# A three-stage model kernel on one core: the router's product by tiles of tokens, norms two tiles ahead, the second pointwise product in three passes

**Trace summary.** How to read it: one execution, slowest core, us unless ns; L and a number is a source line. 1 busy time by engine, 2 the same in 40 slices (tenths; PEclk the granted TensorE clock), 3 DMA queues, 4 the chain that set the end, 5 groups by cost and what they waited for, 6 DMA issues and landing times.

```text
span 2735.8 us, 33041 instructions
## 1 busy us (share of the span) xinstructions
PE 2415.8 (88%) x11662; PEld 1945.1 (71%) x11662; DVE 1992.7 (73%) x2260; ACT 1590.6 (58%) x1883; POOL 522.4 (19%) x428
## 2 busy tenths in 40 slices
PE   5999999789995937999999959997893799999994
PEld 4777788789995816888888847764341688888883
DVE  4656477567766557999999945999315799999993
ACT  4767523344433225888888844554412588888883
POOL 0133200222211001111111006887000111111100
PEclk8999999799997968999999979998997899999997
DMA  3234332557756356999999930102114699999994
GB/s 115 91 121 139 100 93 82 188 174 228 228 193 235 140 223 239 386 395 394 396 397 395 380 127 31 39 24 94 53 77 161 229 386 395 396 396 394 397 381 157
DMA packets 223169, 620.08 MB, mean 227 GB/s; under 512 B 9824, under 2 KB 80992, under 8 KB 223072
## 3 DMA queue, kind: packets, MB, share of 16 engines
q1 hardware_dynamic: 213856, 585.22, 57.2%
q0 software_dynamic: 9216, 33.56, 4.9%
HBM read 543.11 MB, written 75.63 MB: 226 GB/s over the span
## 4 chain that ended last, share of the span: by engine, by line
PE 74%; DVE 15%; ACT 3%; DMA 3%; issue 2%; POOL 2%; SPq 0%; DVEq 0%; POOLq 0%; ACTq 0%
PE ps L2211 39%; PE ps L264 12%; PE ps L2036 8%; PE ps L2343 4%; DVE ps L1839 4%; PE ps L2154 2%; POOL arena L1027 2%; DVE arena L1449 1%; PE ps L2277 1%; PE ps L2176 1%; PE ps L1940 1%; PE ps L411 1%; PE ps L2201 1%; PE ps L2230 1%; DVE idxu L1732 1%
## 5 line engine op out<-in xcount | busy, mean ns | idle before, releaser
L2211 PE MATMUL ps<-expert_high,expert_x_parts 128*128 128x512 f32 x2048 | 568.0, 395 | 15.2 <-DVE expert_x_parts L1770 15.2
L2211 PEld LDWEIGHTS ps<-expert_high,expert_x_parts 128*128 128x128 f32 x2048 | 386.8, 190 | 96.2 <-issue 10.9
L264 PE MATMUL ps<-stream_parts,weight_parts 128*128 128x512 f32 x1536 | 364.7, 395 | 0.1
L1285 ACT ACTIVATE expert_high<-expert_gate 128x1024 fp32r<-128x1024 f32 x272 | 286.2, 1061 | 85.4 <-PE ps L2211 78.3
L264 PEld LDWEIGHTS ps<-stream_parts,weight_parts 128*128 128x128 f32 x1536 | 286.3, 188 | 62.8 <-issue 3.8
L1765 DVE TENSOR_TENSOR expert_gate_low<-expert_gate,expert_high 128x1024 fp32r<-128x1024 f32 x272 | 319.5, 1219 | 15.1 <-ACT expert_high L1285 11.9
L1765 DVE TENSOR_TENSOR expert_up_low<-expert_up,expert_high 128x1024 fp32r<-128x1024 f32 x256 | 295.8, 1219 | 21.3 <-ACT expert_high L1285 21.3
L2036 PE MATMUL ps<-arena 128*128 128x128 f32 (+1 forms) x2464 | 293.8, 283 | 16.6 <-DVE arena L1574 7.7
L2036 PEld LDWEIGHTS ps<-arena 128*128 128x128 f32 x2464 | 289.7, 199 | 21.0 <-DVE arena L1574 9.6
L1285 ACT ACTIVATE expert_high<-expert_up 128x1024 fp32r<-128x1024 f32 x256 | 263.5, 1058 | 55.0 <-PE ps L2211 45.2
L2211 PE MATMUL ps<-expert_high,expert_hidden_parts 128*128 128x512 f32 x1024 | 286.4, 392 | 5.0 <-DVE expert_hidden_parts L1775 5.0
(11 more groups left out here) (235 smaller groups left out, 3500.1 us busy)
## 6 DMA issues: line engine op xcount, KB each, us to landing
expert_gate<-in_w_gate SPq DMA_DIRECT2D x64, 2048.0 KB, 11.3
expert_up<-in_w_up SPq DMA_DIRECT2D x64, 2048.0 KB, 10.2
expert_down<-in_w_down SPq DMA_DIRECT2D x60, 2048.0 KB, 11.2
arena<-nat SPq DMA_DIRECT2D x38, 512.0 KB, 5.8
arena<-in_w_in SPq DMA_DIRECT2D x32, 512.0 KB, 4.8
arena<-qk_t SPq DMA_DIRECT2D x28, 512.0 KB, 7.1
nat<-arena SPq DMA_DIRECT2D x24, 512.0 KB, 3.4
qk_t<-arena SPq DMA_DIRECT2D x16, 512.0 KB, 3.5
```

The costliest lines, as they stand in the source:

```text
L264: last = pe.matmul(out, lhs[:, a_, k, :], rhs(b_, k), start=(k == 0 and n == 0), stop=(k == KT - 1 and n == len(parts) - 1))
L1285: act.activation(HIGH[:, slot_of(kind, e, k), :], RAW[home(kind, e)][:, k, :], ACT.Copy).then_inc(ms["high"], 1)
L2211: last = pe.matmul(ps[:, bank + half_, :], lhs[:, x_, k, :], w_[:, half_ * HALF:(half_ + 1) * HALF], start=(k == 0 and n == 0), stop=(k == ...
```

**Starting point.**

| quantity | value |
| --- | --- |
| time, median of 3 | 2735.08 us |
| the profiled execution's own time | 2737.6 us |
| its span | 2735.8 us |
| busy in the span: TensorE, VectorE, ScalarE, GpSimd | 88%, 73%, 58%, 19% |
| TensorE busy of the 50 us from 0 / from 950 | 19.47 / 29.16 us |
| TensorE busy of the 40 us from 1600 | 13.65 us |
| TensorE busy of the 60 us from 2060 | 18.76 us |
| granted TensorE clock, mean | 0.936 |
| granted clock in those four stretches | 0.76 / 0.78 / 0.58 / 0.70 |

**Computes.**

```python
for i in range(2):
    hn = rms_norm(x, norm_mix[i])
    mix = gated_deltanet_mixer(hn, ...) if i == 0 else conformer_conv_mixer(hn, ...)
    x = x + mix
    x = x + expert_choice_moe(rms_norm(x, norm_ffn[i]), w_router[i], w_gate[i], w_up[i], w_down[i])
return rms_norm(x, final_norm)

def conformer_conv_mixer(hn, w_pw1, b_pw1, dw_w, dw_b, ln_g, ln_b, w_pw2, b_pw2):
    a, gate = jnp.split(hn @ w_pw1 + b_pw1, 2, axis=-1)
    u = centred_depthwise_conv(a * jax.nn.sigmoid(gate), dw_w) + dw_b
    u = jax.nn.silu(layer_norm(u, ln_g, ln_b))
    return u @ w_pw2 + b_pw2

def expert_choice_moe(hn, w_router, w_gate, w_up, w_down):   # 16 experts, 128 tokens each
    probs = jax.nn.softmax(hn @ w_router, axis=-1)
    aff, tok = lax.top_k(probs.transpose(0, 2, 1), 128)
    xin = hn[bidx, tok]
    hid = silu(xin @ w_gate) * (xin @ w_up)                  # per expert
    y = (hid @ w_down) * aff[..., None]
    return jnp.zeros_like(hn).at[bidx, tok].add(y)
```

**Change tried.**

- The load of x is in three parts (tile 0, tiles 1 to 3, tiles 4 to 7) instead of two; at the start, tile 0 and the gain are issued ahead of the constants, and the first projection weights ahead of the masks.
- In norms 0 and 2 VectorE scales two tiles ahead of its subtractions. Parts of the first half of the next product (gates, or the first gate columns of the pointwise product) are issued between the last three transposed tiles.
- In the output stage the first half of tile 0's product stands before the transposes of tile 1, and four of the weight splits on ScalarE stand behind the first square.
- The second pointwise product has its weights and `u` split, and makes three passes; `u` is made ready in stretches of 256, 256 and 512 tokens.
- The router's product is by tiles of tokens, with the tokens stationary and the 16 columns moving, so that its result needs no copy and no transposes; in layer 1 most tiles are issued inside the loop of the second pointwise product.
- The first expert's gate weights in layer 1 are loaded after the second pointwise product instead of before it.
- Small moves: the order of two steps of the top-k loop, a copy of indices ahead of a wait.

The diff, cut to its core:

```diff
-    xs = tiles(160, 2, D)
+    xs, xs_e = tiles(160, 2, D), tiles(186, 2, D)
...
-    def in_parts(pe, out, lhs, rhs):
+    def scaled(n, u):
+        return xs_e[:, u, :] if n == 2 else xs[:, u, :]
+
+    EARLY_KS = ((NT - 3, range(0, 3)), (NT - 2, range(3, 6)), (NT - 1, range(6, KT)))
+
+    def in_parts(pe, out, lhs, rhs, ks=range(KT)):
 
         parts = ((0, 0), (0, 1), (1, 0))
-        for k in range(KT):
+        for k in ks:
...
-    FIRST = 3
+    X_PARTS = ((0, 1), (1, NT // 2), (NT // 2, NT))
+
+    def load_x_part(sp, src, n):
+        lo, hi = X_PARTS[n]
+        sp.dma_start(X[:, lo:hi, :], src[lo * P:hi * P, :].rearrange("(t p) d -> p t d", p=P)).then_inc(s_x[n], 16)
 
     def load_x(sp, src):
-        for n, (lo, hi) in enumerate(((0, FIRST), (FIRST, NT))):
-            sp.dma_start(X[:, lo:hi, :], src[lo * P:hi * P, :].rearrange("(t p) d -> p t d", p=P)).then_inc(s_x[n], 16)
+        for n in range(3):
+            load_x_part(sp, src, n)
...
-        dst = HR[:, 0, :, ds(x * P, P)] if parts else HT[:, :, ds(x * P, P)]
+        dst = HR[:, 0, :, ds(t * P, P)] if parts else (HT_E if n == 3 else HT)[:, :, ds(x * P, P)]
...
+    def norm_act(act, n, lo, hi, transpose):
+
+        for t in range(lo, hi):
+            for part_, (first, _) in enumerate(X_PARTS):
+                if t == first:
+                    act.wait_ge(s_x[part_], {0: 1, 2: 3, 4: 4}[n] * 16)
+            if t < NT:
+                norm_tile(act, n, t)
+            if t >= 2 and transpose:
+                norm_evac(act, n, t - 2, 2 * ((t - 2) % 2) * (2 if n else 1), True)
...
+        for t in range(2):
+            norm_ahead(dve, n, t)
+
+    def norm_ahead(dve, n, t):
+        norm_rstd(dve, n, t)
+        dve.wait_ge(tp_done, t + 1 + before(n, "tp_done"))
+        dve.scalar_tensor_tensor(scaled(n, t % 2), X[:, t, :], rstd[:, ds(t, 1)], gain[:, :], ALU.mult, ALU.mult
+                                 ).then_inc(xs_done, 1)
+
+    def norm_lows(dve, n, lo, hi):
+
+        for t in range(lo, hi):
+            if t + 2 < NT:
+                norm_ahead(dve, n, t + 2)
             dve.wait_ge(hi_done, t + 1 + n // 2 * NT)
-            dve.tensor_tensor(HR[:, 1, :, ds(t * P, P)], pair(2 * u).rearrange("p (k n) -> p k n", k=KT),
+            dve.tensor_tensor(HR[:, 1, :, ds(t * P, P)], pair(2 * (t % 2) * (2 if n else 1)).rearrange("p (k n) -> p k n", k=KT),
                               HR[:, 0, :, ds(t * P, P)], ALU.subtract).then_inc(ht_done, 1)
...
+    def norm_turns(pe, n, lo, hi):
+        for t in range(lo, hi):
+            norm_turn(pe, n, t, t % 2, 2 * (t % 2) * (2 if n else 1), 1)
...
+    UH, UL, W2H, W2L = LOW[0], LOW[1], HIGH, LOW[2]
+    HT_E = tiles(32, KT, T)
+    U_PARTS = ((0, 2 * P), (2 * P, HALF), (HALF, T))
...
             sp.dma_start(cst[:, n * P:(n + 1) * P], a["consts"][:, col:col + P]).then_inc(s_cst, 16)
-        load_x(sp, a["x"])
-        load_gain(sp, 0)
-
+        load_x_part(sp, a["x"], 1)
         sp.dma_start(wg, a["w_gates"]).then_inc(b_small, 16)
         sp.dma_start(cw, a["conv_w"]).then_inc(b_small, 16)
         sp.dma_start(abias[0:E, 0:2], a["gate_bias"]).then_inc(b_small, 16)
...
+        load_x_part(sp, a["x"], 2)
+        for m in range(2):
+            sp.dma_start(wq[m], a["w_in"][w_block(m)]).then_inc(w_loaded[m], 16)
...
-            if l == 1:
-
-                sp.wait_ge(e_conv, KT + 2)
-                load(GATE, 0, 0)
...
             if l == 0:
                 sp.wait_ge(d_mm, NT)
-                load(GATE, 0, 0)
-                load(GATE, 0, 1)
-            for kind in (UP, DOWN):
+            else:
+                sp.wait_ge(e_pw2, NT)
+            for kind in (GATE, UP, DOWN) if l == 0 else (GATE, DOWN, UP):
+                if l and kind == UP:
+                    sp.wait_ge(ms["logits"], 1 + base["logits"])
                 for part_ in range(2):
                     load(kind, 0, part_)
             sp.wait_ge(xs_done, NT + before(n, "xs_done"))
...
-        sp.dma_start(w2, a["w_pw2"].rearrange("(k p) n -> p k n", p=P)).then_inc(w2_loaded, 16)
+        sp.dma_start(RAW[DOWN][:, :, :], a["w_pw2"].rearrange("(k p) n -> p k n", p=P)).then_inc(w2_loaded, 16)
...
-                pool.wait_ge(ms["y"], e + 2 + base["y"])
                 pool.tensor_copy(ids[0], idxT[:, ds(e, 1)]).then_inc(ms["idg"], 1)
                 pool.wait_ge(ms["idg"], n_idg + base["idg"])
+                pool.wait_ge(ms["y"], e + 2 + base["y"])
...
             if c < NT:
                 act.wait_ge(d_ss, c + 1)
                 act.activation(ssd[:, u, :], ssd[:, u, :], ACT.Sqrt, scale=1.0 / P, bias=epsb).then_inc(d_rms, 1)
+            if c == 0:
+                act.wait_ge(wo_loaded, 16)
+                wo_high(4, KT)
+                for d in range(2):
+                    act.wait_ge(o_stored[d], 16 * NT)
...
-            act.wait_ge(ms["lt_mm"], 1 + base["lt_mm"])
-            act.activation(LT, pair(0)[0:E, :], ACT.Copy).then_inc(ms["lt"], 1)
...
+        act.sem_inc(sq_done, 1)
+        norm_act(act, 2, 0, NT - 1, True)
         w_high_part(0, 1)
+        norm_act(act, 2, NT - 1, NT + 2, True)
+        act.wait_ge(e_small, 48)
         w_high_part(0, 0)
...
+        act.wait_ge(w2_loaded, 16)
+        for k in range(KT):
+            act.activation(W2H[:, k, :], RAW[DOWN][:, k, :], ACT.Copy).then_inc(w_high, 1)
...
+        for n, (lo, hi) in enumerate(U_PARTS):
+            for k in range(KT + 1):
+                if k < KT:
+                    act.wait_ge(e_xn, n * KT + k + 1)
+                    act.activation(RAW[UP][:, k, lo:hi], U[:, k, lo:hi], ACT.Silu, scale=ccol[:, 3 * KT + k:3 * KT + k + 1],
+                                   bias=ccol[:, 4 * KT + k:4 * KT + k + 1]).then_inc(e_uh, 1)
+                if k:
+                    act.wait_ge(e_uh, silu_turn(n, k - 1))
+                    act.activation(UH[:, k - 1, lo:hi], RAW[UP][:, k - 1, lo:hi], ACT.Copy).then_inc(e_uh, 1)
...
+        norm_first(dve, 0)
+        norm_lows(dve, 0, 0, NT // 2)
         dve.wait_ge(b_small, 48)
         dve.tensor_copy(GR[:, 0], wg).then_inc(g_split, 1)
         dve.wait_ge(g_split, 1)
         dve.tensor_tensor(GR[:, 1], wg, GR[:, 0], ALU.subtract).then_inc(g_split, 1)
+        norm_lows(dve, 0, NT // 2, NT - 2)
         split(0)
+        norm_lows(dve, 0, NT - 2, NT)
+        norm_over(dve, 0)
...
+                dve.match_replace(pt[1 - r % 2], v8, pt[r % 2], -1.0).then_inc(ms["top"], 1)
                 dve.max_index(i8, v8, pt[r % 2]).then_inc(ms["top"], 1)
-                dve.match_replace(pt[1 - r % 2], v8, pt[r % 2], -1.0).then_inc(ms["top"], 1)
-                dve.wait_ge(ms["top"], 3 * r + 3 + base["top"])
+                dve.wait_ge(ms["top"], 3 * r + 2 + base["top"])
+            dve.wait_ge(ms["top"], 3 * (CAP // 8) + base["top"])
...
+        norm_first(dve, 2)
+        norm_lows(dve, 2, 0, NT - 3)
         w_low_part(0, 1)
+        norm_lows(dve, 2, NT - 3, NT)
+        norm_over(dve, 2)
+        dve.sem_inc(e_pre, 2)
+        dve.sem_inc(e_conv, 2)
+        dve.wait_ge(e_small, 48)
+        dve.wait_ge(e_zero, 4)
         w_low_part(0, 0)
...
+        for k in range(KT):
+            dve.wait_ge(w_high, w2_turn(k))
+            dve.tensor_tensor(W2L[:, k, :], RAW[DOWN][:, k, :], W2H[:, k, :], ALU.subtract).then_inc(w_split, 1)
+        dve.wait_ge(e_ln, 2)
+        for n, (lo, hi) in enumerate(U_PARTS):
+            for k in range(KT + 3):
+                if k < KT:
+                    dve.tensor_tensor(U[:, k, lo:hi], U[:, k, lo:hi], rb[:, lo:hi], ALU.mult).then_inc(e_xn, 1)
+                if k >= 3:
+                    dve.wait_ge(e_uh, high_turn(n, k - 3))
+                    dve.tensor_tensor(UL[:, k - 3, lo:hi], RAW[UP][:, k - 3, lo:hi], UH[:, k - 3, lo:hi], ALU.subtract
+                                      ).then_inc(e_u, 1)
...
+        def gate_part(half_, ks):
+            return in_parts(pe, ps[:, 4 + half_, :], GR, lambda b_, k: HR[:, b_, k, half_ * HALF:(half_ + 1) * HALF], ks)
+
+        norm_turns(pe, 0, 0, NT - 3)
         pe.wait_ge(g_split, 2)
+        for t, ks in EARLY_KS:
+            norm_turns(pe, 0, t, t + 1)
+            pe.wait_ge(ht_done, NT // 2 + 2)
+            gate_part(0, ks)
         pe.wait_ge(ht_done, NT + 2 + before(0, "ht_done"))
-        for half_ in range(2):
-            last = in_parts(pe, ps[:, 4 + half_, :], GR, lambda b_, k: HR[:, b_, k, half_ * HALF:(half_ + 1) * HALF])
-        last.then_inc(gate_mm, 1)
+        gate_part(1, range(KT)).then_inc(gate_mm, 1)
...
+        d_turn(0, 0)
+        d_product(0, 0, (0,))
+        for c in range(1, NT + 1):
             u = c % 2
             if c < NT:
                 d_turn(c, u)
-            if c:
-                d_product(c - 1, 1 - u)
+            d_product(c - 1, 1 - u, (1,) if c == 1 else (0, 1)).then_inc(d_mm, 1)
             if c >= 3:
                 norm_turn(pe, 1, c - 3, 1 - u, 2, 2)
 
+        def route(l, t):
+
+            n, x = 2 * l + 1, t if l else CENTRE_OUT[t]
```

(112 more changed lines are left out.)

59 lines of the change are left out of this document (10 added, 49 removed).

**Outcome.** Faster: a run takes 1.7% less time than it did.

| kernel | time, median | ratio to before, 95% interval |
| --- | --- | --- |
| before, run beside it | 2735.89 us (4 runs) | |
| changed | 2688.53 us (4 runs, 2687.5 to 2690.95) | 0.9827 (0.981 to 0.9844) |

The change takes 47.4 us off. The forecast was 62 off, 2673 us, with a range that holds the measured time. The profiled execution took 2689.4 us, its span is 2687.6 us.

A forecast was written before the change was run, and what follows sets the result against it. Where the change acts, TensorE was taken as the last wait or part of a chain of small steps between stages. Terms -14 -10 -6 -21 -6 -6 -4 = -67, 5 us allowed back: 2673 us, range 2656 to 2694.

The forecast's parts named there:

- Second product: Second pointwise product: 48 split matmuls at 10.93 us replace 32 plain at 13.74, 8 x 2.8 = -22; perhaps +1 at its start.
- The start: Kernel start: norms begin about 7 us sooner, half the gate product (24 matmuls, 5.5 us) hides under them: -14 us.
- Two tiles of lead: Norm at the kernel's start: working two tiles ahead saves 1 or 2 us, within the -14.
- The pointwise stage: Before the pointwise stage: part of a 6.43 us wait for the whole x load and half a product go, -10 us.
- The output stage: Output stage: tile 0's first half product fills idle time after the weights' low parts at 849.9; full product 10.9 us: -6.
- The router in layer 0: Layer 0's end: last half, copy and transposes leave; 0.1 us a 16-column matmul, 1.6 us a tile; 6 us sooner.
- The rival that the prediction named: Routers: 16-column matmul costs 0.43 us like a 512-column one, about 40 us more per layer, near 2750 us; slower: chance 0.02.
- The router in layer 1: Layer 1: about 12 us sooner at its end, against 6 or so of routes inside the loop; -6 in the sum.
- The early expert load: Dropping the early expert load costs nothing: tens of microseconds of routing still cover it.
- Tails: Tails and the last norm: -4 us.
- 5 us held back: Whole kernel: 5 us allowed back for waits that surface and a lowered clock.

**Why the prediction was right in sum and wrong about the router.**

**The main cause.** The kernel is 47.4 us faster because work on the chain became cheaper or moved under waits at three places. The second pointwise product is the largest: with it put back to one plain float32 pass the kernel took 2709.33 us, 19.4 us more than the changed one by the ratios. The half products issued among the last transposed tiles of two norms are next: with them put back behind the norms it took 2700.73 us, 12.0 us more by the ratios, of which the traces place 4.6 us at the start and 4.2 in the pointwise stage. Such a difference is good to some 6 us. Those two make 31 of the 47 us. The two were undone each by itself, not together. The rest was not undone in a run of its own: by the stretches of the two traces it is the earlier start of the norms, the output stage and the end of layer 1's router, less what the router costs in layer 0. 3.5 us of it, a VectorE step ahead of the scan, may not be the change's at all (last section).

**Second product, forecast -22 for eight tiles and -21 for the step: right.** A tile fell from 13.74 us (32 plain matmuls) to 11.04 (48 split ones). The start of the loop came 1.7 us later in relation to the stage before (35.5 us after the mean product, and 33.1 with the splits taken out again); 1 was forecast. Undoing it cost 19.4 us.

The Trainium skill (FP8 and Floating Point Precision, "TensorE Precision Notes") has a true float32 product make four passes through the array. The trace goes the same way and not quite as far: 13.74 us against 11.04 is 1.24, where four passes against three would be 1.33.

**The start, forecast -14: right in size, with one detail wrong.** The forecast had the norms begin 7 us sooner. Tile 0 was in fact scaled at 8.80 us in place of 16.86, but tiles 1 to 3 landed only at 12.42 us, so that the second scaling came at 14.24 where it had been at 18.39: 4 us. (The profiles of the six other kernels with these loads have that landing at 10.5 to 10.9 us, so nearly 2 us of the start belong to this profile and not to the change.) At the end of the first products the gain is 13.2 us: 5.6 because they begin sooner after the norm, 5.5 for 24 matmuls already done, and 2.1 because they run faster (0.230 us each in place of 0.247; granted clock of the first 45 us 0.79 before, 1.00 after). With the half product put back behind the norm the start took 4.6 us longer, where 5.5 had been forecast for it. Two tiles of lead were forecast at 1 or 2 us; with one tile of lead, here and in norm 2, the kernel took 2689.31 us, 2.2 us more, not told from zero, and the start some 3 us more in its trace.

**The pointwise stage, forecast -10: right in size, only in part for the reason given.** The mean product at its end came 11.0 us sooner in relation to the stage before. The forecast counted on a part of 6.43 us, which it took for the load of the whole x; that was the first three tiles alone, and loading tile 0 by itself brought nothing: tiles 1 to 3 landed 7.05 us after their issue. With the half product put back behind the norm the stage took 4.2 us longer. The rest is a faster product (0.230 us a matmul in place of 0.252, at a granted clock of 1.00 in place of 0.90) and a shorter norm: from the landing to the product behind it 28.2 us in place of 31.7, although the half product now lies inside. The second tile of lead is not the cause of that, since with one tile of lead it took 26.4 us; which of the other moves is, no run shows.

**The output stage, forecast -6: right in size, not in the reason.** It gained 4.9 us. The forecast gave it to tile 0's half product. In fact the first transposes already stood 4.3 us nearer (844.28 us before, 823.25 after, with 16.7 us gained earlier), where ScalarE squares tile 0 ahead of four weight splits and no longer behind them. This was read from the two traces and not undone in a run. The half product (830 to 838 us) began at a granted clock of 0.50 (825 to 835 us), the load of the next tile's inputs took 13.50 us and ended the next wait, and tile 1's product took 12.51 us where it had taken 10.93.

**The router in layer 0, forecast -6: this step failed.** The prediction took 0.1 us for a matmul of 16 columns, 1.6 us for the sixteen of a tile, from eight tiny transposes that had taken 0.68 us. At full clock that is right: inside layer 1's loop sixteen of them took 1.69 us on the chain. In layer 0 a tile took 3.4 us, because 128 such matmuls stand alone there and the granted clock was 0.50 all the while; the logits came 7.5 us later than in the old form, and with the old router put back in layer 0 alone the stretch from the ScalarE copy ahead of the router to the logits took 20.9 us in place of 31.1, and the kernel 2684.96 us, 3.8 us less, which lies inside the interval. Eight tiles at 3.4 us in place of 1.7 are 13.5 us, which is the whole miss of this step. Filling the idle gap in front of them with wide matmuls moved the fall of the clock by 3 us and didn't stop it. Putting two wide matmuls behind each tile's sixteen brought the clock back to 1.00 and the sixteen to 1.69 us, with the same expert weights being loaded beside them (the DMA engines fully busy in both kernels). So it was the narrow matmuls, standing alone, that let TensorE down to 1.2 GHz and kept it there. The rival that the prediction named, that a narrow matmul costs what a wide one does, had the right place and half the right size: 0.21 us and not 0.43.

The Trainium skill (TensorE: Matmul & The Clock Gate, "LDWEIGHTS (loading the stationary operand)") gives a weight load as its columns divided by 1.2, in ns: 107 ns for 128 columns. The trace agrees at full clock, with 1.69 us for sixteen, 0.106 each; it doubles at half clock.

With TensorE busy without a pause from 941.6 to 970.3 us, its granted clock stayed at 0.50. The same page ("What's actually happening") has a busy engine return to 2.4 GHz; the measurement decides here, and it differs for this stream of narrow matmuls.

**The router in layer 1, forecast -12 at its end and +6 in the loop.** The loop cost was right: a route, the sixteen narrow matmuls of one tile, took 1.69 us, and the loop with four of them ahead of the last product's end came out 15.9 us shorter in all. The end gained 4.8 us and not 12. The last three tiles' routes ran mostly at half clock (granted 0.63 from 2022 to 2026 us, 0.50 from 2026 to 2034), 2.87 us for one and 6.65 for two, 4.4 us more than three at full clock; that is the larger part of the 7 us missing.

**The early expert load, forecast to cost nothing: right.** From the logits to the first expert product layer 1 took 51.5 us (2034.08 to 2085.59) against 52.8 before.

**Tails, forecast -4:** about 1 us, in layer 0's experts, and nothing at the end of the kernel. The sum of the terms was 67 us and missed by 20, which is what the two router terms come to (13.5 and 7 us). Two gains that no term had foreseen made up for smaller misses elsewhere: 3.0 us in the two top-k stretches, and 3.5 us from a VectorE step ahead of the scan (6.49 us before, 3.04 after), which the change doesn't touch. With 5 us held back the forecast was still 15 us too low, near the edge of its range (2694); that the time fell inside it owes something to luck.

**What to carry to other kernels.**

Price a matmul by what stands around it: a short row of narrow products among wide ones ran at full clock, 128 of them alone at half, for the same instructions. Swapping the operands to save a copy and a few transposes turned 32 wide matmuls into 128 narrow ones, and paid only where they could be threaded through a loop of wide ones.

Where a stage ends in small steps between engines, products that need only the first tiles can be issued among the last ones; here that was worth 4.6 and 4.2 us by the traces for 24 matmuls that take 5.5 us.

A plain float32 product took 13.74 us where three split passes took 11.04; the splits cost 2.4 us once, ahead of the loop, and nothing that shows inside it.

**What the runs showed that I had not expected.**

- TensorE busy without a pause from 941.6 to 970.3 us at a granted clock of 0.50; with four wide instructions after every sixteen narrow ones the clock was 0.70 and 0.61 in the two stretches of 5 us from 941 us on and 1.00 in each one after them, to the end of the routes.
- The first part of a load split off small lands early (tile 0 was in use at 4.25 us) and the next part lands later: tiles 1 to 3 at 12.42 us (10.5 to 10.9 in six other kernels with the same loads), where three tiles in one load, ahead of all else but the constants, were in use at 8.73.
- One VectorE step just ahead of the scan took 6.48 us in the trace before and 3.03 us in the one after; its line takes 0.76 us elsewhere on the chain. A GpSimd fill of two pieces runs beside it. The timelines, GpSimd and VectorE, before and then after:

```profile
500.12 6.96 POOL L932 MEMSET arena<- 128x4096 f32 x2 [146.58 <-PE ps L264]
501.15 6.48 DVE L1446 TENSOR_SCALAR arena<-arena 128x1024 f32<-128x1024 f32 x1 [6.95 <-ACT arena L1151]
```

```profile
486.89 7.52 POOL L932 MEMSET arena<- 128x4096 f32 x2 [146.53 <-PE ps L269]
487.92 3.03 DVE L1460 TENSOR_SCALAR arena<-arena 128x1024 f32<-128x1024 f32 x1 [6.93 <-ACT arena L1152]
```

  The step ends with the whole fill in one and about half way through it in the other, as if VectorE stood still while a piece runs. Both lengths occur among kernels that share this step unchanged (6.49 us also in the two with added wide matmuls, about 3 in the four others), so some 3.5 us of any comparison of two profiles here can be this and not the change. Nothing was run to test it. The Trainium skill (SBUF — State Buffer, section "SBUF: two separate sides") has VectorE, in a two-port mode, and GpSimd take a shared pair of SBUF ports as a lock for a whole instruction; these two timelines agree with it.
